# Output weights split inside the m-LSTM, output products interleaved with its last turns

**Profile.** The page is one execution under the profiler, slowest core; times in us unless marked ns, Lnnn a source line. Parts: engine busy times, 40 slices in busy tenths (PEclk is TensorE's granted clock), DMA queues, the critical chain, the costliest instruction groups (busy, mean ns, idle before and its releaser), DMA issues.

```text
span 2395.2 us, 52283 instructions
## 1 busy us (share of the span) xinstructions
PE 2296.8 (96%) x22135; PEld 2174.3 (91%) x22135; DVE 1903.0 (79%) x2191; ACT 1713.6 (72%) x2414; POOL 288.0 (12%) x223
## 2 busy tenths in 40 slices
PE   7999999989796699999999999999999999999997
PEld 5778988979585699999999999999999999999997
DVE  5626666547524899999999989999899998999986
ACT  7324545367423588888888888888888888888885
POOL 3322212243220000000000000000000000000000
PEclk9999999999898799999999999999999999999999
DMA  4112111232335699999999999999999999999993
GB/s 132 36 63 86 46 48 48 81 118 90 101 118 193 222 361 354 382 346 367 367 352 382 347 368 368 349 378 354 363 372 350 371 360 355 379 353 369 361 349 132
DMA packets 337372, 633.05 MB, mean 264 GB/s; under 512 B 12652, under 2 KB 66060, under 8 KB 337012
## 3 DMA queue, kind: packets, MB, share of 16 engines
q1 hardware_dynamic: 329476, 611.47, 71.7%
q0 software_dynamic: 7664, 18.25, 3.9%
HBM read 603.72 MB, written 25.89 MB: 263 GB/s over the span
## 4 chain that ended last, share of the span: by engine, by line
PE 86%; issue 5%; DVE 4%; ACT 2%; DMA 1%; POOL 1%; POOLq 0%; ACTq 0%; DVEq 0%
PE ps L1984 41%; PE ps L2008 20%; PE ps L651 5%; PE ps L1655 4%; PE ps L744 4%; PE ps L673 4%; PE ps L721 2%; PE ps L690 1%; PE ps L1280 1%; PE ps L2020 1%; PE ps L1264 1%; PE ps L709 1%; PE ps L1677 1%; PE ps L1959 1%; DMA w<-in_w_in 0%
## 5 line engine op out<-in xcount | busy, mean ns | idle before, releaser
L2142 DVE TENSOR_TENSOR wlo<-raw,whi 128x2048 bf16<-128x2048 f32 (+1 forms) x436 | 962.9, 2222 | 50.9 <-ACT whi L2048 46.8
L2048 ACT ACTIVATE whi<-raw 128x2048 fp32r<-128x2048 f32 (+1 forms) x436 | 804.7, 1859 | 35.5 <-PE ps L2008 35.4
L1984 PE MATMUL ps<-xx,whi 128*128 128x264 f32 x4512 | 594.4, 287 | 4.8 <-DVE xx L2193 4.8
L1984 PEld LDWEIGHTS ps<-xx,whi 128*128 128x128 f32 x4512 | 560.2, 189 | 5.0 <-DVE xx L2193 5.0
L2008 PE MATMUL ps<-hx,whi 128*128 128x264 f32 x2256 | 300.7, 288 | 0.0
L1984 PE MATMUL ps<-xb,wlo 128*128 128x132 bf16 x4512 | 297.1, 220 | 0.0
L2008 PEld LDWEIGHTS ps<-hx,whi 128*128 128x128 f32 x2256 | 281.9, 188 | 0.0
L1984 PEld LDWEIGHTS ps<-xb,wlo 128*128 128x128 bf16 x4512 | 266.7, 97 | 7.2
L2142 DVE TENSOR_TENSOR wlo_last<-raw,whi_last 128x2048 bf16<-128x2048 f32 (+1 forms) x108 | 240.4, 2226 | 10.9 <-ACT whi_last L2048 10.5
L2058 ACT ACTIVATE low<-ps 128x264 f32<-128x264 f32 x352 | 137.5, 391 | 115.0 <-PE ps L1984 104.9
L2048 ACT ACTIVATE whi_last<-raw 128x2048 fp32r<-128x2048 f32 (+1 forms) x108 | 201.4, 1865 | 8.5 <-PE ps L2008 8.5
(11 more groups left out here) (246 smaller groups left out, 3546.7 us busy)
## 6 DMA issues: line engine op xcount, KB each, us to landing
raw<-in_w_gate SPq DMA_DIRECT2D x80, 2048.0 KB, 13.2
raw<-in_w_up SPq DMA_DIRECT2D x80, 2048.0 KB, 10.9
raw<-in_w_down SPq DMA_DIRECT2D x64, 2048.0 KB, 11.0
raw<-in_w_down SPq DMA_DIRECT2D x32, 1536.0 KB, 8.3
raw<-in_w_gate SPq DMA_DIRECT2D x16, 1024.0 KB, 9.3
raw<-in_w_up SPq DMA_DIRECT2D x16, 1024.0 KB, 11.8
vw<-in_w_in SPq DMA_DIRECT2D x28, 256.0 KB, 3.0
w<-in_w_in SPq DMA_DIRECT2D x12, 512.0 KB, 4.7
```

Of the source, the lines that this page charges most:

```text
L1984: mm = pe.matmul(banks(b + i)[:, 0:width], w[:, k, i * P:(i + 1) * P], x[:, k], start=(first and k == 0), stop=(not first and k == KD - 1) ...
L2048: nc.scalar.activation(shaped(whi[n % R_SPLIT], u), unit_raw(raw, ex, u), ACT.Copy).then_inc(hi_ready, 1)
L2142: nc.vector.tensor_tensor(shaped(wlo[n % R_SPLIT], u), unit_raw(raw, ex, u), shaped(whi[n % R_SPLIT], u).bitcast(F32), ALU.subtract).then_ ...
```

**Starting point.**

| | us |
|---|---|
| time, median of 3 runs | 2398.46 (2397.46 to 2402.61) |
| time of the profiled execution | 2396.97 |
| its span | 2395.2 |
| TensorE busy | 2296.8 (96%) |
| VectorE busy | 1903.0 (79%) |
| ScalarE busy | 1713.6 (72%) |
| GpSimd busy | 288.0 (12%) |

**Reference program.**

```
h = rmsnorm(x, g_mix);  z = h @ w_in
oa = rmsnorm(diff_attention(q, k, v, lam), g_da_out) * (1 - lam_init)      # 4 heads of 128
hm = bidir_mlstm(mq, mk, mv, gates forward, gates backward)                # 4 heads of 128
hm = rmsnorm(hm, g_ml_out) * sigmoid(mo)
x = x + concatenate([oa, hm]) @ w_out                                      # 1024 x 1024
x = x + expert_choice_moe(rmsnorm(x, g_ffn), w_router, w_gate, w_up, w_down)  # 16 experts
```

**Patch.** The eight blocks of `w_out` are loaded and split during the second half of the m-LSTM, into memory that is dead by then: blocks 0 to 3 into the halves of `MQK` whose head has been scored, the others into spare room and into buffers of the m-LSTM. ScalarE and VectorE make the high and low parts at the steps in `WO_STEPS`. The rows of the first product are split at step 38. The order of the chunks is changed so that group 0's chunks 1 and 2 come first, the meta rows third. The last five turns of the m-LSTM are issued by TensorE inside product 0, and product 0 waits no longer for all sums to be read; its PSUM banks are others. The high parts of the rows go to two buffers in turn instead of one for all, so from the third on they wait for the product two before. `gffn` lies elsewhere and is loaded after the last turn, and the experts' ring of five slots begins at its last slot. Three semaphores are merged into one, `pad_clear`. The core of the diff:

```diff
+A_SPARE = A_Q + 2 * NC5 * (T + P) * 4 + 2 * (T + P) * 4 + 2 * 2 * T * 4
+A_B0 = A_W + 7 * D * 4
+A_B1 = A_Q + 5 * 2 * KD * 256 * 4
...
-        wo, wo_lo = Map(nc, base, A_QK, A_END).both("wo", [P, KD, G * T])
-        wo_hi = Map(nc, base, A_WO, A_QK)("wo_hi", [P, KD, D], F32R)
-        wo_loaded = [sem(f"wo_loaded{k}") for k in range(KD // 2)]
+        head_map = Map(nc, base, A_QK, A_END)
+        wo_a, wo_a_lo = head_map.both("wo_a", [P, 2 * HEADS, G, T])
+        wo_a_hi = Map(nc, base, A_QK, A_END)("wo_a_hi", [P, 2 * HEADS, G, T], F32R)
...
+        pw1 = A_Q + NC5 * (T + P) * 4
...
+        wo_raw, wo_low_t, wo_high_t = {}, {}, {}
+        for k in range(KD):
+            if k < HEADS:
+                wo_high_t[k], wo_raw[k], wo_low_t[k] = (x[:, k::HEADS, half, 0:512] for x, half in ((wo_a_hi, 0), (wo_a, 1), (wo_a_lo, 1)))
+            else:
+                whole, low = Map(nc, base, raw_at[k], A_END).both(f"wo{k}", [P, 2, 512])
+                wo_raw[k], wo_low_t[k] = whole[:], low[:]
+                wo_high_t[k] = Map(nc, base, hi_at[k], A_END)(f"wo_hi{k}", [P, 2, 512], F32R)[:]
+        wo_loaded = [sem(f"wo_loaded{k}") for k in range(KD - 1)]
+        wo_loaded.insert(5, wo_loaded[4])
         wo_high, wo_low = sem("wo_high"), sem("wo_low")
...
-        WO_ORDER = [0, 4, 1, 5, 2, 6, 3, 7]
+        WO_ORDER = [0, 1, 2, 4, 5, 3, 6, 7]
 
         def high_wo(act, i):
             k = WO_ORDER[i]
-            if i == 0:
+            act.wait_ge(wo_loaded[k], 32 if k in (4, 5) else 16)
+            if k in (4, 5, 6):
+                act.wait_ge(n_done, 35)
+            if k == 6:
+                act.wait_ge(ew_ready, 35)
+            if k == 7:
                 act.wait_ge(n_done, 40)
-            if i % 2 == 0:
-                act.wait_ge(wo_loaded[i // 2], 32)
-            nc.scalar.activation(wo_hi[:, k], wo[:, k, 0:D], ACT.Copy).then_inc(wo_high, 1)
+            nc.scalar.activation(wo_high_t[k], wo_raw[k], ACT.Copy).then_inc(wo_high, 1)
 
         def low_wo(dve, i):
             k = WO_ORDER[i]
             dve.wait_ge(wo_high, i + 1)
-            nc.vector.tensor_tensor(wo_lo[:, k, 0:D], wo[:, k, 0:D], wo_hi[:, k].bitcast(F32), ALU.subtract).then_inc(wo_low, 1)
-
+            nc.vector.tensor_tensor(wo_low_t[k], wo_raw[k], wo_high_t[k].bitcast(F32), ALU.subtract).then_inc(wo_low, 1)
+
+        mix_high, mix_low = sem("mix_high"), sem("mix_low")
+        mix_hi = [Map(nc, base, at, A_END)(f"mix_hi{i}", [P, KD, P], F32R) for i, at in enumerate((A_B0, A_B1))]
+        o_chunks = [(0, 1), (0, 2), (None, 0), (1, 1), (1, 2), (0, 3), (1, 3), (0, 4), (1, 4)]
+        o_rows = [2 * N_META if g is None else P for g, _ in o_chunks]
+        o_col = [0 if g is None else mixcol(g, c) for g, c in o_chunks]
+
+        def high_mix(act, i):
+            at = slice(o_col[i], o_col[i] + o_rows[i])
+            nc.scalar.activation(mix_hi[i % 2][:, :, 0:o_rows[i]], mixT[:, :, at], ACT.Copy).then_inc(mix_high, 1)
+
+        def low_mix(pool, i):
+            at = slice(o_col[i], o_col[i] + o_rows[i])
+            pool.wait_ge(mix_high, i + 1)
+            nc.gpsimd.tensor_tensor(mix_lo[:, :, at], mixT[:, :, at], mix_hi[i % 2][:, :, 0:o_rows[i]].bitcast(F32),
+                                    ALU.subtract).then_inc(mix_low, 1)
...
+    WO_STEPS = (31, 36, 40, 41, 42, 43, 44, 47)
+    MIX_STEP = 38
...
+        wo_rows = e["w_out"].rearrange("o (k p) (n c) -> (o p) k n c", p=P, n=2)
+
+        def load_wo(k):
+            sp.dma_start(e["wo_raw"][k], wo_rows[:, k]).then_inc(e["wo_loaded"][k], 16)
+
+        load_wo(4)
+        load_wo(5)
         for u in range(2, len(units)):
...
-        wo_rows = e["w_out"].rearrange("o (k p) n -> (o p) k n", p=P)
-        for i, k in enumerate(e["WO_ORDER"]):
-            if i % 2 == 0:
-                sp.wait_ge(s_done, NC5 * (HEADS + i // 2 + 1))
-            sp.dma_start(e["wo"][:, k, 0:D], wo_rows[:, k]).then_inc(e["wo_loaded"][i // 2], 16)
+            if u >= 6:
+                sp.wait_ge(s_done, NC5 * (u - 1))
+                load_wo(u - 6)
+        sp.wait_ge(s_done, NC5 * 7)
+        load_wo(2)
+        sp.wait_ge(n_done, NC5 * 7)
+        load_wo(6)
+        sp.wait_ge(s_done, NC5 * 8)
+        load_wo(3)
+        sp.wait_ge(n_done, NC5 * 8)
+        load_wo(7)
...
-        for s in range(LAST):
+        for s in range(N + NC5):
             if s < N:
                 scores(s)
             if 0 <= s - NC5 < N:
                 sums(s - NC5)
             if s - 11 in outs:
-                turn_out(outs.index(s - 11))
+                turn_out(pe, outs.index(s - 11))
...
+            if s == MIX_STEP:
+                e["low_mix"](pool, 0)
...
-            if 0 <= s - N - 5 < KD:
-                e["high_wo"](act, s - N - 5)
+            if s in WO_STEPS:
+                e["high_wo"](act, WO_STEPS.index(s))
+            if s == MIX_STEP:
+                act.wait_ge(hT_read, 2)
+                act.wait_ge(e["mix_loaded"], 16)
+                e["high_mix"](act, 0)
...
-            if 0 <= s - N - 5 < KD:
-                e["low_wo"](dve, s - N - 5)
+            if s in WO_STEPS:
+                e["low_wo"](dve, WO_STEPS.index(s))
+
+    return turn_out
...
@@ -1510,7 +1570,8 @@
 def weight_ring(nc, e):
 
     ring = Map(nc, e["base"], A_Q, A_END)
-    return [ring(f"raw{i}", [P, 2 * KD * 256]) for i in range(NR)]
+    slots = [ring(f"raw{i}", [P, 2 * KD * 256]) for i in range(NR)]
+    return slots[-1:] + slots[:-1]
...
-    gffn = tiles("gffn", [P, D])
...
+    mix_hi, mix_high, mix_low, p_ready = (e[k] for k in "mix_hi mix_high mix_low p_ready".split())
+    parts = Map(nc, base, A_MO, A_Q + (NR - 1) * 2 * KD * 256 * 4)
+    gffn = parts("gffn", [P, D])
+    parts = Map(nc, base, A_B1 + D * 4, A_QK)
...
-    chunks = [(None, 0)] + [(g, c) for g in range(G) for c in range(1, NC5)]
-    rows = [2 * N_META] + [P] * (NZ - 1)
-    col = [0] + [mixcol(g, c) for g, c in chunks[1:]]
+    chunks, rows, col = e["o_chunks"], e["o_rows"], e["o_col"]
+    META = chunks.index((None, 0))
+    OUT_BANKS = (4, 0)
...
+        sp.wait_ge(e["hT_read"], N_OUT)
+        sp.dma_start(gffn[:], e["g_ffn"].to_broadcast([P, D])).then_inc(gffn_loaded, 16)
...
-                                    ALU.subtract).then_inc(mix_low, 1)
+        for i in range(1, NZ):
+            e["low_mix"](pool, i)
+
+    TURN_HM = {(0, 1): 5, (0, 3): 6, (0, 5): 7, (0, 6): 8, (0, 7): 9}
...
-            if i == 1:
-                pe.wait_ge(n_read, N_SUMS)
+            else:
+                pe.wait_ge(p_ready, N_SUMS - 1 + i)
             pe.wait_ge(mix_low, i + 1)
             for j, k in enumerate(e["WO_ORDER"]):
                 if i == 0:
                     pe.wait_ge(wo_low, j + 1)
-                for i3, (m, w) in enumerate(((mix_hi, wo_hi), (mix_hi, wo_lo), (mix_lo, wo_hi))):
+                hi, lo = mix_hi[i % 2][:, k, 0:R], mix_lo[:, k, col[i]:col[i] + R]
+                for i3, (m, w) in enumerate(((hi, wo_high_t), (hi, wo_low_t), (lo, wo_high_t))):
                     for n in range(2):
-                        mm = pe.matmul(banks(2 * (i % 2) + n, R)[:, 0:512], m[:, k, col[i]:col[i] + R],
-                                       w[:, k, 512 * n:512 * (n + 1)], start=(j == 0 and i3 == 0),
+                        mm = pe.matmul(banks(OUT_BANKS[i % 2] + n, R)[:, 0:512], m, w[k][:, n], start=(j == 0 and i3 == 0),
                                        stop=(j == KD - 1 and i3 == 2))
+                if (i, j) in TURN_HM:
+                    e["turn_hm"](pe, TURN_HM[i, j])
             mm.then_inc(o_done, 1)
...
         def high_mix(i):
-            at = slice(col[i], col[i] + rows[i])
-            nc.scalar.activation(mix_hi[:, :, at], mixT[:, :, at], ACT.Copy).then_inc(mix_high, 1)
+            if i >= 2:
+                act.wait_ge(o_done, i - 1)
+            e["high_mix"](act, i)
 
         act.wait_ge(hT_read, N_OUT)
-        act.wait_ge(e["mix_loaded"], 16)
-        high_mix(0)
+        act.wait_ge(n_done, N_SUMS)
         high_mix(1)
...
+            if i == 0:
+                dve.wait_ge(gffn_loaded, 16)
```

More of the change, by code:

```diff
@@ L196, in build @@
         mv_loaded, mix_loaded = sem("mv_loaded"), sem("mix_loaded")
-        mv_clear = sem("mv_clear")
+        pad_clear = sem("pad_clear")
         spr = [Map(nc, base, A_W + 8 * T * i, A_S)(f"spr{i}", [P, 2 * T]) for i in range(2)]
@@ L221, in build @@
         project(nc, locals())
-        wo, wo_lo = Map(nc, base, A_QK, A_END).both("wo", [P, KD, G * T])
-        wo_hi = Map(nc, base, A_WO, A_QK)("wo_hi", [P, KD, D], F32R)
-        wo_loaded = [sem(f"wo_loaded{k}") for k in range(KD // 2)]
+        head_map = Map(nc, base, A_QK, A_END)
+        wo_a, wo_a_lo = head_map.both("wo_a", [P, 2 * HEADS, G, T])
+        wo_a_hi = Map(nc, base, A_QK, A_END)("wo_a_hi", [P, 2 * HEADS, G, T], F32R)
+        row_bytes = D * 4
+        pw1 = A_Q + NC5 * (T + P) * 4
+        raw_at = {4: A_SPARE, 5: A_SPARE + row_bytes, 6: A_Q + 2 * row_bytes, 7: pw1}
```

(76 more changed lines are left out.)

**After the run.** The edit hardly moved the run time (-0.27%).

The changed kernel takes 2392.5 us (median of 9 runs, 2389.48 to 2394.16) against 2398.69 us before (9 runs beside them, 2397.46 to 2402.61): ratio 0.9973, 95% interval [0.9964, 0.9982], 6.2 us less. The profiled execution takes 2391.23 us, its span is 2389.4 us. TensorE's busy time is as before (2297.2 us against 2296.8); what went away is time in which it stood.

The account below looks back on a forecast made before the run. It took TensorE as the limit, save a 19 us stretch behind the last sums where it works 4.85 us. A 10 us gain, partly lost to splits in the sums and earlier steps, left 7 us net: 2391.5 us, between 2386 and 2397.

Parts of the forecast that it names:

- Product 1 10 us earlier, seen from the end of the sums: Output products after the m-LSTM: undisturbed, product 1 would start near 632 rather than about 642.4, a gain of 10 us.
- The wait between the last turn and product 1: Product 1's rows split only behind the last turn's store: about 0.6, 1 and 2.4 us with GpSimd's low part.
- product 0 and the turns were to end 16.3 us behind the sums: Undisturbed, product 0 would run from 611.2 for 11.4 us plus 5 us of turns, to about 627.5.
- the 1.09 us a turn of the forecast: Last five turns between product 0's parts: about 1.1 us each, the first shorter, 5 us in all.
- 2 to 3 us lost in the last five sums: Last sums, 6.94 us before: five low parts on VectorE, 1.21 us each, cost 2 to 3 us there.
- At most 1 us for the two earlier splits: Earlier m-LSTM steps: two splits fit the idle time beside TensorE, to within 1 us.
- Nothing changed behind it: Behind the filled stretch: nothing changes, the experts just start earlier; TensorE is fed at 11.37 us a product.
- the case in which the kernel would become slower: Splits hold up VectorE in the m-LSTM, turns stall product 0, stalls lower the clock: 2403 us; slower had chance 0.07.
- 2391.5 us, 7 us net: Whole kernel: 7 us net gain, 2391.5 us, between 2386 and 2397; faster by over 0.2% with 0.70.

**Why the prediction held, and where a step missed.**

The main cause of the 6.2 us is that TensorE no longer stands through the norms behind the m-LSTM's last sums: product 0 fills that time. It started at the end of the sums instead of 19.0 us behind it, and product 1 started 20.9 us behind the sums instead of 31.5. With the five turns put back ahead of product 0, and the splits left early, the kernel took 2395.4 us, so 2.9 of the 6.2 us were gone. It stayed 3.8 us below the kernel before although its last turn came no sooner (13.4 us behind the sums, 13.3 before): product 0 followed that turn at once, where the kernel before had waited another 4.6 us for the last splits of `w_out` and of its first rows. With the splits of `w_out` put back behind the sums, ahead of the last turns' stores, and product 0 still beside the norms, it took 2393.5 us; the 1 us by which this is more than the changed kernel lies within the scatter of the two. So most of the gain stays wherever those splits stand, as long as none stands behind the store of a turn. Either of the two edits undone leaves more than half of the gain, as both shorten the same stretch; together they are worth less than their sum.

Point by point:

- **Product 1 10 us earlier, seen from the end of the sums.** Held: 10.5 us (31.5 less 20.9). The wait between the last turn and product 1, for a store, a high part and a low part, had been forecast as some 4 us and was 4.3. Ahead of it the sum came out by luck: product 0 and the turns were to end 16.3 us behind the sums and ended 16.6 us behind them, but the five turns held TensorE for about 2 us and not 5, as the last three took 0.60 us each at the higher level of TensorE's clock, with the next part of product 0 some 0.36 us behind their start (the 1.09 us a turn of the forecast came from a stretch at a granted clock of 0.63); against that, a stop of 1.58 us ahead of the first turn and some 1.4 us of low clock behind that stop were not in the sum.
- **2 to 3 us lost in the last five sums.** The way was right, the size was too high: 1.34 us (8.28 against 6.94). Four of the low parts stood there, the fifth came at 615.55 us, behind the sums; and while VectorE made the first ones, TensorE still had free banks. From the third of the five sums on it went at VectorE's pace, 1.84 us a sum (610.93 to 612.77) against 1.39 before.
- **At most 1 us for the two earlier splits.** Held, at about 0.35 us by the place in the trace (with the early split of product 0's rows). But the stretch ahead of the last sums was late by another 1.0 us that no term had: two blocks' loads, moved ahead of the rows that GpSimd's mask waits for, brought those rows some 2.3 us later (531.2 us against 528.6, less 0.3 by which all ran late). That is read from the two traces; no run took those loads away.
- **"Nothing changed behind it": a product 1 of the usual 11.4 us, only earlier.** This step failed. Behind the wait of 4.3 us between the last turn and product 1, product 1 ran its first 5.3 us at half clock and took 13.83 us, not 11.4. With the wait filled by 16 products whose result nobody reads it took 11.40 us beside as many transfers; with product 1's rows split ahead of the last turn, neither the wait nor the slow product was there, and the kernel took 2384.1 us. The forecast had seen this wait, and had named lowered clocks only for the case in which the kernel would become slower. The Trainium skill's page "TensorE: Matmul & The Clock Gate", section "HAM oscillation — how this bites in real kernels", describes this for a wait between bursts of matmuls: it takes the clock to half, and the next burst starts cold. The trace agrees, with 0.60 granted in the 6.7 us behind the wait.
- **2391.5 us, 7 us net.** Measured 2392.5. That it came so near is luck in part, since the misses nearly cancelled: 0.7 to 1.7 us too much was taken for the last sums and up to 0.6 for the earlier splits, product 1 came 0.5 us sooner than forecast, and about 1 us was gained behind product 1 that no term had; against that, 1.0 us for the moved loads and 2.4 us for the clock were not taken at all, and 0.5 us is the scatter of single executions ahead of the m-LSTM's first sums.

**What to carry to other kernels.**

Work that depends on little is best put, on the engine that sets the end, into the time in which that engine waits for a serial tail on others; then the wait that this leaves, here for the split of the next product's rows, is the next thing to move: here it cost its own 4.3 us and 2.4 us of low clock behind it, and moving that split brought 8.4 us, more than the whole change. In a wave of engines that each work a list in order, look for the ring before moving work between them: an item that stands behind a wait for the very engine that it feeds runs at the pace of the ring. With each split behind the store of a turn, and that turn behind the part of product 0 that needed the split before, a round took 6.8 us and the kernel 2412 us. A load that is issued early goes ahead of what is needed next: two blocks issued just ahead of the mask's rows brought these some 2.3 us later, by the traces alone, and no run tried them behind the rows.

**What the runs showed of the hardware.**

In the kernel with all eight splits of `w_out` put behind the last sums, a norm of GpSimd (128x512, inputs in SBUF) that takes 1.04 us in the median took 5.5 us, from 621.68 to 627.2 us, while VectorE made four differences of 128x1024 back to back, from 621.67 to 626.3: it ended 0.9 us behind them. The Trainium skill's page "SBUF — State Buffer", section "Who interferes with whom", says that an instruction of VectorE with two inputs in SBUF contends with one of GpSimd that reads SBUF, and that the shared ports are an exclusive lock. The trace agrees: by these times GpSimd waited through four instructions in a row, in one norm of one execution. In the kernel before the reverse stands: a norm of GpSimd began at 618.77 us and took 1.19 us, and VectorE's difference that began behind it at 618.99 us took 2.06 us, where the others take 1.21.

In the changed kernel the stop of 1.58 us before the first of the last turns was also followed by a low clock: the matmul pairs from 620.80 to 623.36 us took 1.05 us each, the later ones 0.62. Transfers at a DMA share of 0.98 in the first 5.6 us of product 1 cost it at most 0.3 us: with the wait ahead of it filled it took 11.40 us, and the later products 11.13 to 11.36.
